# Last two layers of a four-layer network: the gate projection in seven block products, with the convolution taken from the assembled gate

**Trace summary.** How to read it: one execution, slowest core, us unless ns; L and a number is a source line. 1 busy time by engine, 2 the same in 40 slices (tenths; PEclk the granted TensorE clock), 3 DMA queues, 4 the chain that set the end, 5 groups by cost and what they waited for, 6 DMA issues and landing times.

```text
span 2403.1 us, 35469 instructions
## 1 busy us (share of the span) xinstructions
PE 2356.5 (98%) x14240; PEld 2024.2 (84%) x14240; DVE 1664.4 (69%) x2308; ACT 1067.0 (44%) x1667; POOL 488.4 (20%) x327
## 2 busy tenths in 40 slices
PE   9999999999999999999999899999999999999999
PEld 8877889999877788999887778898888777888888
DVE  6876677767687667686676767765567776776555
ACT  5575334334466434343544652433344475343332
POOL 3012111212200302121332420113123202021311
PEclk9999999999999999999999999999999999999999
DMA  5210222322311122323221112323322111222322
GB/s 190 70 37 30 89 93 104 106 96 98 107 53 37 53 79 97 106 102 110 88 88 53 36 36 86 107 88 107 104 90 104 53 37 47 85 97 98 109 92 88
DMA packets 33715, 201.42 MB, mean 84 GB/s; under 512 B 3856, under 2 KB 4112, under 8 KB 16144
## 3 DMA queue, kind: packets, MB, share of 16 engines
q1 hardware_dynamic: 33120, 198.63, 24.2%
q10 hardware_dynamic: 432, 0.53, 0.1%
HBM read 197.05 MB, written 2.10 MB: 83 GB/s over the span
## 4 chain that ended last, share of the span: by engine, by line
PE 69%; issue 13%; DVE 10%; ACT 3%; DVEq 2%; POOL 2%; POOLq 1%; ACTq 0%; DMA 0%
PE bank L2196 15%; PE bank L2198 15%; PE bank L2197 15%; PE bank L2489 5%; PE bank L2490 5%; PE bank L2491 5%; PE bank L2342 2%; PE bank L2379 2%; PE bank L2403 2%; DVE a_conv L1591 1%; DVE w_lo L1046 1%; PE bank L2325 1%; POOL w_all L2068 1%; DVE neg_max L1951 1%; ACT w_hi L406 1%
## 5 line engine op out<-in xcount | busy, mean ns | idle before, releaser
L1046 DVE TENSOR_TENSOR w_lo<-w_all,w_hi 128x2048 fp32r<-128x2048 f32 (+3 forms) x148 | 306.4, 2070 | 131.4 <-ACT w_hi L406 130.9
L406 ACT ACTIVATE w_hi<-w_all 128x2048 fp32r<-128x2048 f32 (+3 forms) x148 | 245.4, 1658 | 279.8 <-PE bank L2198 241.0
L2196 PE MATMUL bank<-act_hi,w_hi 128*128 128x512 f32 x704 | 274.2, 389 | 0.2 <-DVE w_lo L1046 0.2
L2197 PE MATMUL bank<-act_lo,w_hi 128*128 128x512 f32 x704 | 274.0, 389 | 0.0
L2198 PE MATMUL bank<-act_hi,w_lo 128*128 128x512 f32 x704 | 273.9, 389 | 0.0
L2066 POOL TENSOR_TENSOR w_all<-w_all 128x512 f32<-128x512 f32 x48 | 65.6, 1367 | 961.0 <-DMA w_all<-weights 961.0
L2196 PE MATMUL bank<-h_ffn_hi,w_hi 128*128 128x512 f32 x640 | 250.0, 391 | 0.0
L2197 PE MATMUL bank<-h_ffn_lo,w_hi 128*128 128x512 f32 x640 | 249.1, 389 | 0.0
L2198 PE MATMUL bank<-h_ffn_hi,w_lo 128*128 128x512 f32 x640 | 249.1, 389 | 0.0
L1069 DVE TENSOR_TENSOR residual<-bank,residual 128x512 f32<-128x512 f32 x160 | 109.9, 687 | 140.5 <-PE bank L2198 139.0
L2196 PE MATMUL bank<-w_hi,h_mix_hi 128*128 128x512 f32 (+2 forms) x484 | 178.2, 368 | 6.9 <-DVE w_lo L1046 6.4
(11 more groups left out here) (422 smaller groups left out, 6066.4 us busy)
## 6 DMA issues: line engine op xcount, KB each, us to landing
w_all<-weights SPq DMA_DIRECT2D x136, 1024.0 KB, 4.9
w_all<-weights SPq DMA_DIRECT2D x48, 768.0 KB, 4.4
w_all<-weights SPq DMA_DIRECT2D x16, 512.0 KB, 3.6
w_all<-weights SPq DMA_DIRECT2D x4, 544.0 KB, 3.8
w_all<-weights SPq DMA_DIRECT2D x8, 256.0 KB, 7.3
x_out<-residual SPq DMA_DIRECT2D x8, 256.0 KB, 2.0
residual<-x_in SPq DMA_DIRECT2D x6, 256.0 KB, 7.6
cst<-consts SPq DMA_DIRECT2D x1, 966.0 KB, 8.8
```

The lines of the kernel that those rows point to most:

```text
L406: nc.scalar.activation(w_hi[s][:, cols], w_raw[s][:, cols], ACT.Copy).then_inc(w_hi_done, 1)
L1046: nc.vector.tensor_tensor(w_lo[s][:, cols], w_raw[s][:, cols], w_hi[s][:, cols].bitcast(F32), ALU.subtract).then_inc(w_ready, 1)
L2196: mm(out, ahi, bhi, start=start, stop=False)
L2197: mm(out, ahi, blo, start=False, stop=False)
```

**Old kernel.**

| what | value |
|---|---|
| time, median of 3 runs | 2401.72 us (2400.0 to 2403.25) |
| time of the profiled execution | 2404.93 us |
| its span in the trace | 2403.1 us |
| granted TensorE clock, mean | 0.996 |
| TensorE busy | 2356.5 us, 98% |
| weight loads busy | 2024.2 us, 84% |
| VectorE busy | 1664.4 us, 69% |
| ScalarE busy | 1067.0 us, 44% |
| GpSimd busy | 488.4 us, 20% |
| DMA, 201.42 MB | mean 84 GB/s |
| TensorE waiting for ScalarE's queue before the turns of the output projection, first two layers (L2325 <- ACTq L890) | 2.4 us, 2 times |

**Reference program.**

```python
for l in range(2):
    ...
    y = jnp.concatenate([ya.reshape(B, S, SWA_Q), yb.reshape(B, S, DIFF_V)], axis=-1)
    x = x + jnp.einsum('bsm,md->bsd', y, w_out[l])
    h = rmsnorm(x, g_ffn[l])
    gate, val = jnp.split(jnp.einsum('bsd,df->bsf', h, w_up[l]), 2, axis=-1)
    gate = centred_dwconv(gate, conv_w[l], conv_b[l])   # three taps along the tokens, plus a bias
    x = x + jnp.einsum('bsf,fd->bsd', jax.nn.silu(gate) * val, w_down[l])
```

**Patch.** In the last two layers the gate groups of the second to fourth chunk take the seven-product form too, as up does: the separate routine of these layers goes, and the routine of the first two layers serves all four. Since a gate tile is then assembled in SBUF in quarters, ScalarE takes the middle tap from there, VectorE adds the two outer taps, and ScalarE applies silu in place, before the up half is multiplied. For these layers the weight-block differences a21 and s4 move from GpSimd to VectorE, as in the first two. The chunks of all four layers are 6, 4, 6, 6. In the output projection of the first two layers, the first two k-steps of the second half of one group (six matmuls) run before a wait in place of behind it.

```diff
@@ -39,7 +39,7 @@
 FT = D_FF // P
-CHUNKS = (6, 6, 6, 4)
+CHUNKS = (6, 4, 6, 6)
 COLS = 256
...
@@ -52,7 +52,7 @@
         if _n >= 1:
-            SEVEN += range(_g, _g + _size) if _lay < LAYERS else range(_g + 1, _g + _size, 2)
+            SEVEN += range(_g, _g + _size)
         _g += _size
...
@@ -583,15 +581,31 @@
+                b = lay >= LAYERS
+
                 g, f = ffn_first(lay), lay * FT
+
+                def middle_tap(j):
+
+                    c = f - lay * FT + j
+                    nc.scalar.activation(silu[j][:, :], gate[j][:, 1:SEQ + 1], ACT.Identity,
+                                         bias=par_b[:, lay - LAYERS, B_CB + c:B_CB + c + 1],
+                                         scale=par_b[:, lay - LAYERS, B_CW + FT + c:B_CW + FT + c + 1]).then_inc(tap_done, 1)
+
+                def conv_silu():
+
+                    for n, j in enumerate((1, 0)):
+                        act.wait_ge(taps_done, conv_tile(lay, f) + n + 1)
+                        act.activation(silu[j][:, :], silu[j][:, :], ACT.Silu).then_inc(conv_silu_done, 1)
+
                 def all_sums():
...
-                plain_pair(lay, False, g, f, 0)
-                plain_pair(lay, False, g + 2, f + 2, 1)
-                plain_pair(lay, False, g + 4, f + 4, 2, all_sums)
+                plain_pair(lay, b, g, f, 0)
+                plain_pair(lay, b, g + 2, f + 2, 1)
+                plain_pair(lay, b, g + 4, f + 4, 2, all_sums)
                 g += 6
...
@@ -609,7 +623,10 @@
                             act.wait_ge(gate_part, q)
-                            act.activation(silu[1][:, :], gate[1][:, 1:SEQ + 1], ACT.Silu).then_inc(silu_part, 1)
+                            if b:
+                                middle_tap(1)
+                            else:
+                                act.activation(silu[1][:, :], gate[1][:, 1:SEQ + 1], ACT.Silu).then_inc(silu_part, 1)
                         elif idx > 0:
...
@@ -619,15 +636,23 @@
                             act.wait_ge(gate_part, q + 1)
-                            act.activation(silu[0][:, HALF:SEQ], gate[0][:, 1 + HALF:1 + SEQ], ACT.Silu).then_inc(silu_part, 1)
+                            if b:
+                                middle_tap(0)
+                                conv_silu()
+                            else:
+                                act.activation(silu[0][:, HALF:SEQ], gate[0][:, 1 + HALF:1 + SEQ], ACT.Silu).then_inc(silu_part, 1)
                         elif idx > 0:
...
                             act.wait_ge(bank_done, done_with(g, 0))
-                            act.activation(silu[0][:, 0:HALF], bank[2 * (g % 2)][:, 0:HALF], ACT.Silu).then_inc(bank_free[2 * (g % 2)], 1)
-                            act.drain().then_inc(silu_part, 1)
+                            if b:
+                                nc.scalar.activation(gate[0][:, 1:1 + HALF], bank[2 * (g % 2)][:, 0:HALF], ACT.Copy).then_inc(bank_free[2 * (g % 2)], 1)
+                                act.drain()
+                            else:
+                                act.activation(silu[0][:, 0:HALF], bank[2 * (g % 2)][:, 0:HALF], ACT.Silu).then_inc(bank_free[2 * (g % 2)], 1)
+                                act.drain().then_inc(silu_part, 1)
                         g += 1
...
@@ -1239,10 +1202,9 @@
                 _, s2, a11, a12, _, a21, s4 = (w_all[s][:, n * BLOCK:(n + 1) * BLOCK] for n in range(7))
-                if g < FIRST[LAYERS]:
-                    dve.wait_ge(w_sums_a, ORDER[g] + 1)
-                    nc.vector.tensor_tensor(a21, a11, a21, ALU.subtract)
-                    nc.vector.tensor_tensor(s4, a12, s2, ALU.subtract).then_inc(w_sums_b, 1)
+                dve.wait_ge(w_sums_a, ORDER[g] + 1)
+                nc.vector.tensor_tensor(a21, a11, a21, ALU.subtract)
+                nc.vector.tensor_tensor(s4, a12, s2, ALU.subtract).then_inc(w_sums_b, 1)
                 dve.wait_ge(a_hi_done, ORDER[g] + 1)
...
@@ -1320,11 +1282,20 @@
+                b = lay >= LAYERS
+
                 def gate_or_up(g):
...
                     return [up[j][:, :] for j in range(2)]
+
+                def silu_wait(g, f, plain, conv):
+
+                    if b:
+                        dve.wait_ge(conv_silu_done, conv_tile(lay, f) + conv)
+                    else:
+                        dve.wait_ge(silu_part, 3 * (ORDER[g] // 2) + plain)
...
@@ -1333,20 +1304,30 @@
                         dve.drain()
-                        dve.wait_ge(silu_part, 3 * (ORDER[g] // 2) + 2)
+                        silu_wait(g, f, 2, 1)
                         nc.vector.tensor_tensor(up[1][:, :], up[1][:, :], silu[1][:, :], ALU.mult).then_inc(prod_done, 1)
...
                         dve.drain()
-                        dve.wait_ge(silu_part, 3 * (ORDER[g] // 2) + 3)
+                        silu_wait(g, f, 3, 2)
                         nc.vector.tensor_tensor(up[0][:, HALF:SEQ], up[0][:, HALF:SEQ], silu[0][:, HALF:SEQ], ALU.mult).then_inc(prod_done, 1)
-                def first_quarter(g):
+                def outer_taps(j, f):
+
+                    c = f - lay * FT + j
+                    left, right = (par_b[:, lay - LAYERS, B_CW + tap * FT + c:B_CW + tap * FT + c + 1] for tap in (0, 2))
+                    dve.wait_ge(tap_done, conv_tile(lay, f) + 2 - j)
+                    nc.vector.scalar_tensor_tensor(silu[j][:, :], gate[j][:, 0:SEQ], left, silu[j][:, :], ALU.mult, ALU.add)
+                    dve.drain()
+                    nc.vector.scalar_tensor_tensor(silu[j][:, :], gate[j][:, 2:SEQ + 2], right, silu[j][:, :],
+                                                   ALU.mult, ALU.add).then_inc(taps_done, 1)
+
+                def first_quarter(g, f):
                     j = 2 * (g % 2)
-                    dve.wait_ge(silu_part, 3 * (ORDER[g] // 2) + 1)
+                    silu_wait(g, f, 1, 2)
                     dve.wait_ge(bank_done, done_with(g, 0))
...
@@ -1397,117 +1378,27 @@
                             last_quarter_rows(g - 1, f)
+                        if b and idx % 2 == 1:
+                            outer_taps(1, f)
                         if idx < n - 1:
...
                             split_lo(g + 1)
+                        if b and idx % 2 == 1:
+                            outer_taps(0, f)
                         if idx % 2 == 0 and idx > 0:
...
                         if idx % 2 == 1 and idx + 1 < n:
-                            first_quarter(g)
+                            first_quarter(g, f)
                         g += 1
...
                     quarter_22(g - 1, gate_or_up(g - 1)[1][:, HALF:SEQ])
-                    first_quarter(g - 1)
+                    first_quarter(g - 1, f)
                     last_quarter_rows(g - 1, f)
...
                     split_lo(g + 1)
-                    for dq in range(QUARTERS):
-                        if chunk + 1 == len(CHUNKS):
...
@@ -2061,16 +1952,11 @@
                 s = g % 2
-                s1, s2, a11, a12, a22, a21, s4 = (w_all[s][:, n * BLOCK:(n + 1) * BLOCK] for n in range(7))
+                s1, s2, a11, _, a22, a21, _ = (w_all[s][:, n * BLOCK:(n + 1) * BLOCK] for n in range(7))
                 pool.wait_ge(w_in[s], 16 * (g // 2))
...
                 nc.gpsimd.tensor_tensor(s2, s1, a11, ALU.subtract).then_inc(w_sums_a, 1)
-                if g >= FIRST[LAYERS]:
-                    nc.gpsimd.tensor_tensor(a21, a11, a21, ALU.subtract)
-                    pool.drain()
-                    nc.gpsimd.tensor_tensor(s4, a12, s2, ALU.subtract)
-                    pool.drain().then_inc(w_sums_b, 1)
...
@@ -2430,9 +2316,11 @@
                     for half in range(2):
-                        part(g, half, range(4))
+                        part(g, half, range(2 if rows_begun and half == 1 else 0, 4))
                         if g == g0 + 1:
                             if half == 0:
+                                if rows_begun:
+                                    part(g, 1, range(2))
                                 pe.wait_ge(mixed, count)
...
@@ -3067,8 +2928,8 @@
             cs = np.r_[f * P:(f + 2) * P]
-            for kind, w, seven in (("gate", gate, seven_gate), ("up", upw, True)):
-                out += [_seven(w, cs)] if chunk >= 1 and seven else _groups([(kind, w, cs, every)])
+            for kind, w in (("gate", gate), ("up", upw)):
+                out += [_seven(w, cs)] if chunk >= 1 else _groups([(kind, w, cs, every)])
         out += _groups([("down", down, slice(c, c + COLS), slice(t * P, (t + n) * P)) for c in range(0, D_MODEL, COLS)])
```

More of the change, by code:

```diff
@@ L208, in extra @@
         def extra(g):
-            if g >= FIRST[LAYERS]:
-                return h_space["e_hi0"], h_space["e_hi1"]
             return h_space[f"e_hi{g % 2}"], h_space[f"e_lo{g % 2}"]
@@ L342, in inputs_at @@
         def inputs_at(lay):
-            return 7 * lay if lay <= LAYERS else 7 * LAYERS + 12 * (lay - LAYERS)
+            return 7 * lay
         def half_of(g):
```

(108 more changed lines are left out.)

**After the run.** Slower: a run takes 1.3% more time than it did.

The changed kernel takes 2432.57 us (median of 4 runs, 2430.84 to 2434.09) against 2402.31 us before: ratio 1.0129, 95% interval 1.0116 to 1.0141. It is 1.3% slower, 30 us, where 2408 us had been forecast, with a range of 2386 to 2424 us.

The account below looks back on a forecast made before the run. TensorE was taken to bound the kernel, with VectorE overloaded in the last two layers. The terms: 2401.7 - 13 - 2 + 24 = 2410 us, stated as 2408 us since slack may take more, range 2386 to 2424.

Parts of the forecast that it names:

- TensorE saves 13 us on sixteen gate groups: Last two layers, eight gate groups a layer: seven-product form takes 10.1 us against 10.9 plain, 0.8 us each, 13 us off TensorE.
- The six matmuls ahead of the wait give 2 us: Output projection of the first two layers: six matmuls fill the two 1.2 us waits for ScalarE, 2 us more saved.
- VectorE needs about 23.4 us a pair, 3 us more than TensorE: Last two layers: VectorE's 20.6 us a gate-up pair, plus two taps and the silu wait, exceeds TensorE's pace by 3 us.
- the terms as given, 20.6 + 1.6 + 1: VectorE's pair in the last two layers: first two layers' load 20.6 us, two taps with drain 1.6, silu wait 1.
- two of the four taps were to fit into 1.56 us: Last two layers: two outer taps of 0.75 us each go into VectorE's 1.56 us wait for ScalarE's high part.
- That makes 24 us of new waits: Last two layers: 5 + 5 + 2 us of new TensorE waits a layer, 24 us in both.
- the slack: A microsecond or two that the semaphores allow VectorE behind TensorE, subtracted from the waits; it may take more than counted.
- the lighter last pair: A chunk's last pair is lighter on VectorE, so only two pairs count as overloaded in a chunk of six.
- The order of the chunks moves no work: Changed chunk order in all four layers: it moves no work, and no time was counted for it.

**Why the prediction was wrong.**

The cause. The gate's new form takes 14 us off TensorE (16 groups from 10.9 to 10.0 us), but VectorE, which does its operations one after the other in program order, then needs 23.5 us for one pair of groups (a gate and an up group) against TensorE's 20.0 us, and TensorE waits for the sums by which VectorE takes its products over. With the four outer convolution taps of a pair left out of VectorE, all signals kept, the kernel took 2398.7 us; with the same operations done on a spare vector that nobody reads it took 2437.5 us; the changed kernel takes 2432.6 us. The taps' time on VectorE is worth 34 us, and turns a gain of about 4 us into a loss of 30. The forecast had the direction and this mechanism right, and the size of the loss wrong.

Step by step:

- *TensorE saves 13 us on sixteen gate groups.* Right. A chunk of six seven-product groups takes 60.0 us where TensorE does not wait, and sixteen groups at 0.9 us are 14 us.
- *The six matmuls ahead of the wait give 2 us.* Right in the trace: the waits of 1.2 us before the transposes are gone in both layers. With this and the new order alone the kernel before took 2400.1 us, ratio 0.9994 with an interval that holds 1, so no effect beyond the measurement's uncertainty is shown.
- *VectorE needs about 23.4 us a pair, 3 us more than TensorE.* Right: 23.5 us (the terms as given, 20.6 + 1.6 + 1, make 23.2). One term was too small: two of the four taps were to fit into 1.56 us in which VectorE waited for ScalarE. They took 2.3 us, as the first lasted 1.54 us beside a GpSimd operation, and with them the low part of the weights came 3.1 us behind the gate's last quarter, in place of 2.0 us.
- *That makes 24 us of new waits: two overloaded pairs in a chunk of six and one in the chunk of four, less the slack.* This is the step that failed, by its size. The seven-product stretches of the last two layers take 366.5 us where TensorE alone needs 320: 46 us, not 24. Of these 33 us are waits. The ones inside the chunks come to 21.5 us, close to the 24. But the forecast let the lighter last pair catch up; in fact a wait stands at the end of every chunk as well (1.45 us in a chunk of six feature tiles, 0.92 us in one of four, 7.6 us in all), because the second pair of taps sits in front of that sum too: with the taps left out all six of these waits are gone, with the weight-block differences left out instead they stay as they are. Another 3.8 us are the waits around the first sum behind the short down projection, of which the next step tells. The other 13 us are no waits at all, and the forecast had no term for them: right after nearly all of the 25 waits TensorE restarts slowly (the second matmul 0.22 us behind the first in place of 0.12, 2 to 3 us in all), and its clock falls.
- *The order of the chunks moves no work*, so no term was given. It moves none, but it adds a wait. With the old order put back in the changed kernel the time is 2426.8 us, 5.8 us less. Behind a down projection of four tiles (22 us) VectorE has the preparation of two weight groups to finish that it had 33 us for before, and in the third layer the first sum of the next chunk comes 2.2 us late. In the kernel before the new order costs nothing that can be measured (2400.1 us with the plain gate, the six matmuls included). That it costs more in front of a chunk that is already too slow on VectorE is how the two runs are read here; of the 5.8 us, 2 to 3 us are waits in the traces, and the half clock comes three times in place of five.

The clock in the middle chunk of the third layer, in slices of 1 us (length, TensorE busy, granted clock, DMA):

```profile
1613.00:1614.00 1.00, 0.67 (x6) 1.00 1.02 434
1614.00:1615.00 1.00, 0.00 (x0) 1.00 0.47 197
1615.00:1616.00 1.00, 0.10 (x1) 0.92 0.00 0
1616.00:1617.00 1.00, 1.00 (x5) 0.50 0.00 0
1617.00:1618.00 1.00, 1.00 (x7) 0.50 0.09 16
1618.00:1619.00 1.00, 1.00 (x6) 0.50 0.00 0
1619.00:1620.00 1.00, 1.00 (x10) 0.87 0.78 147
```

TensorE stands idle for 2.2 us, then works at half the clock (1.2 in place of 2.4 GHz) and starts 5 to 7 matmuls in a microsecond in place of 8 or more, until 1619. Such a stretch comes five times in the last two feed-forward parts of the profiled execution, and never there in the kernel before. Matmuls then stand 0.21 us apart in place of 0.12; one stretch, of about sixteen matmuls, costs 1.5 us, all five some 7 us. So 33 us of waits cost 46 us. Some 3 to 4 us of the 46 stay unassigned.

The sum that the runs give: 2402 - 14 - 2 + 46 = 2432 us. (The 2 us stand for all that lies outside the last two feed-forward parts, 3 us shorter in the trace: the first two layers' seven-product stretches grew there by 4 us, and the rest shrank by more.) The direction and the mechanism were right; the waits and what follows them were forecast at half their size.

One limit of this account: VectorE's busy time is not the whole measure. Without the weight-block differences on VectorE (41 us less of its time, done by nobody) only 15 us came back. A pair still takes 22.4 us: VectorE then waits 0.53 us in it for ScalarE's high part (1.9 us for 2048 columns, issued behind silu in ScalarE's own order), two taps last longer beside GpSimd's operations, and the waits at the chunk ends stay. The taps are worth more (34 us for 56), and they stand directly in front of the sum that TensorE waits for. So the limit is the order of VectorE's queue together with ScalarE's and GpSimd's; how it would run with the taps placed elsewhere was not tried.

**What to carry to other kernels.**

Before moving a stage to a form with fewer matmuls and more vector work, add up the in-order time of one period on the vector engine, its waits included, and compare it with the new period of TensorE, not the old one. If it is longer, count the difference in every period and once more where a run of periods ends, and add a third or so for slow restarts and the lowered clock (13 us on 33 us of waits here, 8 on 25 with the differences left out, 23 on 49 with them on GpSimd). Look first at the operations that stand directly in front of the sum that TensorE waits for: here four of 0.75 us a pair were worth 34 us, and four of 0.68 us elsewhere in VectorE's order 15 us.

**What the runs showed of the hardware.**

Moving two vector operations a group from VectorE to GpSimd made the kernel 26 us slower, though it took VectorE work away. VectorE's operations that read two operands from SBUF lasted longer while GpSimd ran (a convolution tap 1.5 to 1.6 us in place of 0.75, the low part of a weight group 2.85 us in place of 1.76), and those that read one operand from PSUM kept their 0.41 us. With the same operations done by nobody the kernel was 41 us faster than with GpSimd doing them. The Trainium skill, "SBUF — State Buffer", section "SBUF: two separate sides", states that VectorE and GpSimd share one pair of ports, held for a whole instruction by whichever starts first, and that a VectorE operation with two SBUF inputs needs it against a GpSimd operation that reads SBUF. The trace agrees roughly, as GpSimd's spans are themselves rough: a tap that starts at 1628.84, 0.3 us into a GpSimd operation of 1.29 us, ends at 1630.37, 0.55 us after that operation's end; the next one ends at 1632.08, again 0.55 us after the end of the GpSimd operation that it began beside. Alone a tap takes 0.75 us.

The granted clock of the changed kernel fell to 0.50 behind five waits of 1.7 to 2.4 us of a TensorE that was busy before and after, and not behind all such waits: after the one of 2.23 us at 1613.7 it did, after the longest of 2.50 us at 2245.5 it did not.
